# An encoder with a mixture of experts: the put-back of a pair of experts moved behind the next pair's first product, in one-pass parts, with nine places for expert weights

### What is the reference?

```python
def hierarchical_moe(xn, wg, bg, we, be, w1, w3, w2):
    ...
    combine = jnp.sum(jax.nn.one_hot(eid, N_EXPERTS, dtype=jnp.float32) * top_w[..., None], axis=1)
    out = jnp.zeros_like(xf)
    for e in range(N_EXPERTS):
        h = jax.nn.silu(xf @ w1[e]) * (xf @ w3[e])
        out = out + combine[:, e:e + 1] * (h @ w2[e])
    return out.reshape(B, T, D)
```

### What does the change do?

The put-back of a unit is no longer at its end. It runs in the next unit, between the product with w1 and the product with w3; the last one of a layer stands at the layer's end. It multiplies by a 0/1 selection (the sign of the gated one); the gate itself is summed for each row and scales the rows as they leave the banks. The rows are kept as two float32r parts, `y_hi` and the rest `y_lo`, with one matmul for each, both accumulating in one bank. The second half goes to banks 0 and 1, so it no longer waits for the additions of the first half. ScalarE writes both halves of `y_hi`, VectorE both of `y_lo`. Expert tiles go around nine places in a fixed order through the whole stage, the three early ones included, and the loops over pairs are written out on all four engines. The load of the next layer's first weights waits for the last unit's first product alone.

```diff
+N_PHYS = 9
+TILES = 6 * PAIRS
+PHYS_USES = [len(range(i, TILES, N_PHYS)) for i in range(N_PHYS)]
+PHYS_RING = {3 + n: i for n, i in enumerate(sorted(range(4), key=lambda i: LAST_USE[i]))}
+OVER_PHYS = (7, 8, 0)
...
+        selT = nc.alloc_sbuf_tensor_at("selT", [P, T], F32R, offset=nc.sbuf_base - 4 * 4 * T)
+        y_lo = nc.alloc_sbuf_tensor_at("y_lo", [P, D], F32R, offset=nc.sbuf_base - 4 * KD * T)
+        y_hi = nc.alloc_sbuf_tensor_at("y_hi", [P, D], F32R, offset=nc.sbuf_base - 4 * KD * T)
...
-        y_e = zone_t[:, 0:D]
-        selT = zone_y[:, 512:768]
+        gate_scratch = zone_y[:, 1280:1280 + T]
...
+
+        place = [early1[:, :], early2[:, :], early0[:, :]] + [slot(PHYS_RING[i]) for i in range(3, 7)] + [slot(4), slot(5)]
...
+            def load_tile(j, l):
+
+                u, which, item = j // 6, j % 6 // 2, j % 2
+                src = (w1_r, w3_r, w2_r)[which][bass.ds(l * N_EXP + 2 * u + item, 1)].rearrange("o p n -> p (o n)")
+                sp.dma_start(place[j % N_PHYS], src).then_inc(landed_tile[j % N_PHYS], 16)
+
+            def wait_used(which, last):
...
-                        for early_n in (1, 2):
-                            load_early(early_n, l)
+                        for j in range(2):
+                            load_tile(j, l)
                     wait_free(BEFORE[n], l)
                     load(n, l)
                 sp.wait_ge(S["unit_pe"], l * N_UNITS + N_UNITS)
-                load_early(0, l)
-                for i in sorted(range(4), key=lambda i: LAST_USE[i]):
-                    wait_free(LAST_USE[i], l)
-                    load_expert(i // 2, i % 2, l * N_EXP + i % 2)
+                load_tile(2, l)
+                for j in range(3, 7):
+                    wait_free(LAST_USE[PHYS_RING[j]], l)
+                    load_tile(j, l)
                 sp.wait_ge(S["out_pe"], l * 4 + 4)
-                for item in range(2):
-                    load_expert(2, item, l * N_EXP + item)
-
-                for pair in (1, 2):
-                    last = sp.snap(units)
-                    for which in range(3):
-                        items = [i for i in (1, 0) if pair == 1 or not MISSED[2 * which + i]]
-                        if items:
-                            wait_unit(which, last)
-                        for item in items:
-                            loaded = pair + MISSED[2 * which + item]
-                            load_expert(which, item, l * N_EXP + loaded * 2 + item)
-                    sp.reg_add(units, units, 1)
-                with sp.Fori(3, PAIRS) as p:
-                    last = sp.snap(units)
-                    for which in range(3):
-                        wait_unit(which, last)
-                        for item in range(2):
-                            load_expert(which, item, l * N_EXP + p * 2 + item)
-                    sp.reg_add(units, units, 1)
+                for j in range(7, N_PHYS):
+                    load_tile(j, l)
+
+                for j in range(N_PHYS, TILES):
+                    u, which = (j - N_PHYS) // 6, (j - N_PHYS) % 6 // 2
+                    if j == N_PHYS or j % 2 == N_PHYS % 2:
+                        wait_used(which, sp.snap(units) + u)
+                    load_tile(j, l)
+                sp.reg_add(units, units, PAIRS - 1)
...
+                def tiles_of(u, which, k):
+
+                    if u is None:
+                        pe.wait_ge(landed_over[which], (pe.snap(overs) + 1) * 16)
+                        at = [OVER_PHYS[which]]
+                    else:
+                        at = [(6 * u + 2 * which + i) % N_PHYS for i in range(2)]
+                        for i in range(2):
+                            pe.wait_ge(landed_tile[at[i]], (l * PHYS_USES[at[i]] + (6 * u + 2 * which + i) // N_PHYS + 1) * 16)
+                    return [place[i].rearrange("p (k n) -> p k n", k=k) for i in at]
+
+                def hidden(which, u):
+
+                    w = tiles_of(u, which, KD)
+                    o = bank[4 + which]
+                    for k in range(KD):
+                        if u is None:
+                            last = pe.matmul(o[:, :], xgT[:, k, :], w[0][:, k, :], start=(k == 0), stop=(k == KD - 1))
                         else:
...
                             for i in range(2):
+                                last = pe.matmul(o[i * CAP:i * CAP + CAP, :], xgT[:, k, i * CAP:i * CAP + CAP],
+                                                 w[i][:, k, :], start=(k == 0), stop=(k == KD - 1))
+                    last.then_inc(S["m_h"], 1)
...
+                def turn_hidden(r, first):
                     pe.wait_ge(S["m_hid_v"], r + 1)
                     if not first:
-                        pe.wait_ge(S["m_add_v"], r * 4)
+                        pe.wait_ge(S["m_add_v"], pe.snap(put) * 4 + 2)
...
-                    landed_unit(2, r, l, 2)
+                def expert_out(r, u):
+                    w = tiles_of(u, 2, KF)
                     pe.wait_ge(S["m_hT_s"], r + 1)
-                    if not first:
-                        pe.wait_ge(S["m_y_s"], r)
-                        pe.wait_ge(S["m_y_v"], r)
+                    if u != 0:
+                        pe.wait_ge(S["m_y_v"], r * 2)
                     for dh in range(2):
                         for f in range(KF):
-                            if pair:
+                            if u is None:
+                                last = pe.matmul(bank[6 + dh][:, :], hT[:, f, :], w[0][:, f, dh * 512:dh * 512 + 512],
+                                                 start=(f == 0), stop=(f == KF - 1))
+                            else:
                                 for i in range(2):
                                     last = pe.matmul(bank[6 + dh][i * CAP:i * CAP + CAP, :], hT[:, f, i * CAP:i * CAP + CAP],
-                                                     ring_view(4 + i, KF, D)[:, f, dh * 512:dh * 512 + 512],
+                                                     w[i][:, f, dh * 512:dh * 512 + 512],
                                                      start=(f == 0), stop=(f == KF - 1))
-                            else:
-                                last = pe.matmul(bank[6 + dh][:, :], hT[:, f, :],
-                                                 ring_view(4 + f // 2, KF // 2, D)[:, f % 2, dh * 512:dh * 512 + 512],
-                                                 start=(f == 0), stop=(f == KF - 1))
                         last.then_inc(S["m_y"], 1)
 
-                def scatter(r):
-
-                    pe.wait_ge(S["m_selT_s"], r + 1)
+                def put_back():
+
+                    done = pe.snap(put)
+                    pe.wait_ge(S["m_selT_s"], done + 1)
                     for dh in range(2):
-                        pe.wait_ge(S["m_y_v" if dh else "m_y_s"], r + 1)
+                        pe.wait_ge(S["m_y_s"], done * 2 + dh + 1)
+                        pe.wait_ge(S["m_y_v"], done * 2 + dh + 1)
                         for tt in range(TT):
-                            if dh:
-                                pe.wait_ge(S["m_add_v"], r * 4 + tt + 1)
-                            pe.matmul(bank[2 + tt][:, :], selT[:, tt * P:tt * P + P], y_e[:, dh * 512:dh * 512 + 512],
-                                      start=True, stop=True).then_inc(S["m_sc"], 1)
-
-                def unit(r, l, pair, no):
-
-
-                    hidden(r, l, pair, no)
-                    gather(r + l + 1, 0)
-                    turn_hidden(r, l, no == 0)
-                    gather(r + l + 1, 1)
-                    expert_out(r, l, pair, no == 0)
-                    scatter(r)
+                            o = bank[2 + tt if dh == 0 else tt]
+                            pe.matmul(o[:, :], selT[:, tt * P:tt * P + P], y_hi[:, dh * 512:dh * 512 + 512],
+                                      start=True, stop=False)
+                            pe.matmul(o[:, :], selT[:, tt * P:tt * P + P], y_lo[:, dh * 512:dh * 512 + 512],
+                                      start=False, stop=True).then_inc(S["m_sc"], 1)
+
+                def unit(r, u):
+
+                    pe.wait_ge(S["m_xgT_v"], r * 2 + l * 2 + 2)
+                    if u == 0:
+                        pe.wait_ge(S["pos_v"], l + 1)
+                    else:
+                        pe.wait_ge(S["m_hid_v"], r)
+                    hidden(0, u)
+                    if u != 0:
+                        put_back()
+                    hidden(1, u)
+
+                    def free(b):
+                        if u != 0:
+                            pe.wait_ge(S["m_add_v"], pe.snap(put) * 4 + b + 3)
+
+                    gather(r + l + 1, 0, free)
+                    turn_hidden(r, u == 0)
+                    gather(r + l + 1, 1, free)
+                    expert_out(r, u)
+                    if u != 0:
+                        pe.reg_add(put, put, 1)
 
                 g = pe.snap(units) + l
                 for b in range(2):
```

(126 more changed lines are left out.)

### What did one profiled run look like?

The page is one execution under the profiler, slowest core; times in us unless marked ns, Lnnn a source line. Parts: engine busy times, 40 slices in busy tenths (PEclk is TensorE's granted clock), DMA queues, the critical chain, the costliest instruction groups (busy, mean ns, idle before and its releaser), DMA issues.

```text
span 1224.3 us, 18454 instructions
## 1 busy us (share of the span) xinstructions
PE 1157.6 (95%) x6844; PEld 800.6 (65%) x6844; DVE 561.1 (46%) x1008; ACT 365.0 (30%) x669; POOL 80.2 (7%) x72
## 2 busy tenths in 40 slices
PE   4999999999979999999979999999999799999996
PEld 4988888889964444444459888888889744444443
DVE  3487865543553222222255878664534442222223
ACT  4455543323431111111044545523324411111111
POOL 2131110010000000000013211100000000000000
PEclk9999999999989999999989999999999899999999
DMA  9793432326669699999567533322156776999991
GB/s 312 211 303 138 138 138 69 104 79 238 269 274 381 236 410 422 424 426 424 212 233 221 185 138 127 133 85 104 69 217 263 311 312 260 406 426 427 424 425 47
DMA packets 82427, 306.77 MB, mean 251 GB/s; under 512 B 22608, under 2 KB 32912, under 8 KB 69168
## 3 DMA queue, kind: packets, MB, share of 16 engines
q1 hardware_dynamic: 81072, 303.37, 64.2%
q0 software_dynamic: 992, 1.35, 0.6%
q10 hardware_dynamic: 288, 1.05, 0.2%
HBM read 305.33 MB, written 2.95 MB: 252 GB/s over the span
## 4 chain that ended last, share of the span: by engine, by line
PE 83%; DVE 6%; issue 4%; SPq 3%; DMA 2%; ACT 2%; DVEq 0%; ACTq 0%
PE bank L702 25%; PE bank L945 18%; PE bank L976 9%; PE bank L914 6%; PE bank L848 6%; PE bank L993 3%; PE bank L869 3%; SPq L459 2%; PE bank L764 2%; PE bank L820 2%; DMA copies<-in_na_rpb 1%; PE bank L785 1%; PE bank L874 1%; PE bank L950 1%; PE bank L715 1%
## 5 line engine op out<-in xcount | busy, mean ns | idle before, releaser
L1287 DVE TENSOR_TENSOR w_lo<-ring,w_hi 128x1024 fp32r<-128x1024 f32 x148 | 183.7, 1257 | 181.9 <-ACT w_hi L1054 180.8
L702 PE MATMUL bank<-xn_hi,w_hi 128*128 128x256 f32 x832 | 210.9, 291 | 5.7 <-DVE xn_lo L1307 5.7
L945 PE MATMUL bank<-ring,zone_p 128*64 128x512 f32 x928 | 209.4, 594 | 2.1 <-DVE zone_p L1533 2.1
L1054 ACT ACTIVATE w_hi<-ring 128x1024 fp32r<-128x1024 f32 x148 | 154.2, 1057 | 182.5 <-PE bank L702 157.2
L702 PE MATMUL bank<-xn_lo,w_hi 128*128 128x256 f32 x832 | 205.6, 284 | 0.0
L702 PEld LDWEIGHTS bank<-xn_hi,w_hi 128*128 128x128 f32 x832 | 160.4, 193 | 13.9 <-issue 6.8
L702 PEld LDWEIGHTS bank<-xn_lo,w_hi 128*128 128x128 f32 x832 | 160.7, 193 | 0.2
L945 PEld LDWEIGHTS bank<-ring,zone_p 128*64 128x64 f32 x928 | 69.3, 137 | 129.7 <-issue 129.7
L702 PE MATMUL bank<-xn_hi,w_lo 128*128 128x256 f32 x832 | 116.8, 283 | 0.0
L976 PE MATMUL bank<-ring,zone_t 128*64 128x512 f32 x512 | 113.4, 595 | 0.0
L702 PEld LDWEIGHTS bank<-xn_hi,w_lo 128*128 128x128 f32 x832 | 107.5, 192 | 0.0
(11 more groups left out here) (214 smaller groups left out, 1472.4 us busy)
## 6 DMA issues: line engine op xcount, KB each, us to landing
ring<-in_w SPq DMA_DIRECT2D x90, 2048.0 KB, 12.4
ring<-in_w_in SPq DMA_DIRECT2D x32, 2048.0 KB, 8.6
early<-in_w SPq DMA_DIRECT2D x6, 2048.0 KB, 10.1
ring<-in_w_o SPq DMA_DIRECT2D x8, 1024.0 KB, 8.4
ring<-in_w SPq DMA_DIRECT2D x6, 1024.0 KB, 6.8
ring<-in_w_pa SPq DMA_DIRECT2D x2, 2048.0 KB, 7.4
ring<-in_w_pb SPq DMA_DIRECT2D x2, 2048.0 KB, 7.5
zone_b<-copies SPq DMA_DIRECT2D x48, 64.0 KB, 2.7
```

The costliest lines, as they stand in the source:

```text
L702: last = pe.matmul(o, lhs, rhs, start=(first and k == ks[0] and w is w_h and x_ is xn_hi3), stop=(done and low == 1 and k == ks[-1]))
L945: last = pe.matmul(o[i * CAP:i * CAP + CAP, :], xgT[:, k, i * CAP:i * CAP + CAP], w[i][:, k, :], start=(k == 0), stop=(k == KD - 1))
L1054: nc.scalar.activation(part_of(w_hi, n, half), weights_of(n, half), ACT.Copy).then_inc(S["hi_s"], 1)
L1287: V.tensor_tensor(part_of(w_lo, n, half), weights_of(n, half), part_of(w_hi, n, half).bitcast(F32), ALU.subtract).then_inc(S["lo_v"], 1)
```

### How fast was the old version?

| | |
|---|---|
| time, median of 3 runs | 1226.23 us (1224.14 to 1227.42) |
| the profiled execution: own time, span | 1226.01 us, 1224.3 us |
| TensorE busy | 1157.6 us, 95% of the span |
| VectorE, ScalarE busy | 561.1 us (46%), 365.0 us (30%) |
| DMA, whole span | 306.77 MB, 251 GB/s on average |
| put-back (L993) | 136 matmuls, 67.3 us busy: 17 units of 8 |
| first and second product (L945) | 928 matmuls, 209.4 us busy |
| chain that ended last | 83% TensorE, 6% VectorE |

### What happened to the run time?

The edit saved 2.8% of the run time.

The changed kernel takes 1191.83 us (median of 4 runs, 1191.11 to 1193.07), the kernel before 1226.14 us (4 runs): a ratio of 0.9723, with a 95% interval from 0.9706 to 0.9739. The profiled execution has a span of 1191.3 us against 1224.3 us.

The account below looks back on a forecast made before the run. The prediction took TensorE to bound the kernel where the change acts. Taking 2.1 us from each of 15 passages, 32 us in all, with layer ends about even, gave 1194 us, range 1185 to 1207 us.

Parts of the forecast that it names:

- TensorE bounds the stage: Second layer's expert stage: a pair takes 29.59 us with TensorE hardly idle, though DMA's share is 1.00 in later pairs.
- What the put-back would cost: Put-back on TensorE's line: eight one-pass matmuls take 1.9 us, operand changes 0.2 us, in place of 4.27 us; 2.1 us saved.
- What runs beside it: Two copies, two subtractions and four residual additions run on ScalarE and VectorE behind the 7 us product.
- Whether the supply would hold: Expert tiles: nine places bridge 29.5 us of supply against 27.4 us pairs; last tile at 199 us, needed about 209 us.
- The strongest other side: Eight written-out pairs fetched late behind weight queues: 3 us more per pair than saved, near 1240 us; chance of slower 0.05.
- the layers' ends stay even: At each layer's end the last put-back stays exposed, about even with before.
- The sum: 15 passages between units, seven per layer and one to the overflow unit, each lose 2.1 us: 32 us.

### Why the time fell by 34 us, and where the prediction stood

The main cause is that the put-back takes 2.04 us of TensorE's line in place of 4.27 us, fifteen times, on an engine that sets the pace of the expert stages. In the table a passage is the stretch from the put-back's first matmul to the first of the product behind it, and a pair the distance from one pair's first product to the next's; the kernels differ in the put-back, with what feeds and follows it, and in the places for expert tiles. From the second row on the loops are written out:

| put-back | places | put-back's passage | pair | time |
|---|---|---|---|---|
| four passes, own unit's end | six, three early | 4.27 us | 29.59 us | 1226.14 us |
| four passes, own unit's end | nine | 4.26 us | 29.60 us | 1225.14 us |
| four passes, behind the next product | nine | 3.63 us | 28.96 us | 1216.78 us |
| one pass, own unit's end | nine | 2.84 us | 28.16 us | 1203.95 us |
| one pass, behind the next product | six, three early | 2.04 us | 27.4 us, then up to 29.5 us | 1203.59 us |
| one pass, behind the next product | nine | 2.04 us | 27.36 us | 1191.83 us |

- **TensorE bounds the stage.** The prediction read this from a TensorE that hardly idled, while DMA also stood at a share of 1.00. It was right: with nine places and the old put-back the transfers ended earlier, and the kernel took 1225.14 us against 1226.03 us of the kernel before beside it (a ratio of 0.998 to 1.0).
- **What the put-back would cost.** Forecast were 2.1 us saved per passage, from a spacing of 0.12 us for 256 columns doubled to 0.24 us; measured were 2.23 us and 0.23 us. With the rows kept in float32 the moved put-back took 3.63 us, so the one-pass parts make the larger part: 25.0 of the 34.3 us go if they alone are taken back, and 12.1 us if the move alone is. The two don't add up to 34.3 us, since the move is worth less without the one-pass parts: 9.3 us, the ring and the further banks among them. The Trainium skill ("FP8 and Floating Point Precision", section "TensorE Precision Notes") says that true float32 takes four passes through the array. The trace is in line with it: four float32 matmuls took 3.63 us, eight one-pass ones 2.04 us, 0.91 against 0.26 us each with the changes of operand, or 3.6 to 1.
- **What runs beside it.** That the copies, subtractions and additions would hide behind the next product was right: in the changed kernel no wait stands in the put-back between pairs. Left at its unit's end, the same put-back waits 0.55 us for VectorE's subtraction.
- **Whether the supply would hold.** The prediction put the last tile at 199 us into the stage and TensorE's need of it at 209 us. Measured were about 202 and 210 us (1162.6 and 1170.58 against 960.64 us). That nine places bridge the gap was right, and the kernel with six places shows what they are worth: TensorE waited for tiles in the last three passages of each layer and the kernel took 1203.59 us, 11.8 us more. Seven or eight places were not run. The ring is worth 0.9 us by itself and 11.8 us beside the shorter put-back. The Trainium skill ("DMA: Bandwidth & Descriptors", section "Specifications") gives 435 GB/s as the ceiling of the fabric. The trace stays just under it: while TensorE waited for tiles the windows show 424 to 430 GB/s, and no window read here is above 431.
- **The strongest other side** was that written-out pairs would be fetched too late, 3 us a pair. It did not come about: written out, with the old put-back, a pair took 29.60 us where the loop took 29.59 us. Its price was also summed loosely: 1240 us is 3 us a pair on top of the forecast of 1194 us, while 3 us a pair beyond what is saved, as it was put, would come to some 1270 us.
- **The step that was off** is the forecast that the layers' ends stay even. It held in the second layer, which lost 0.1 us. In the first layer the passage to the overflow unit gave 2.5 us in place of 2.1 us and the rest of the end some 1 us. Part of this is a stop of TensorE ahead of the overflow unit: it took 0.6 to 0.8 us in the three kernels with the put-back at its own unit's end, and is in none of the three that have it behind the next product. From the last product to the next norm the first layer became 0.7 us shorter and the second 0.1 us longer. In the second, VectorE's last additions began 0.69 us late; they stand behind the overflow unit that this layer skips, and with the additions ahead of it this delay was gone. The 0.3 us that are left in the first layer were not taken apart.
- **The sum.** The forecast of 32 us was fifteen passages of 2.1 us. In the profiled executions the passages gave 33.7 us and the layers' ends 0.9 us, and 1.7 us went elsewhere, nearly all before the first expert stage, where the kernels scatter by as much. So the spans differ by 33.0 us; the medians differ by 34.3 us.

How much of the 4.27 us the second pair of banks took away alone was not run: every kernel with a moved or a one-pass put-back uses the four banks. The kernel before shows what was there to gain. This is the line on its put-back in the table of TensorE's waits (us in total, times, longest):

```profile
PE bank L993 <- DVE h L1554: 5.3, 15, 0.4
```

The waiting for the additions comes to 5.3 us of idle time in the whole kernel.

### What carries over to other kernels?

Two resources that both stand at full share are told apart by asking which of them still holds finished work: tiles that land well before their product show that the engine sets the pace, and a faster engine then lives on that lead. Reckon the lead over the whole stage before shortening the engine's work: here a third of the gain needed three more places, which by themselves were worth 0.9 us. A short piece of work that ends a unit and waits for two engines in turn costs less behind the next unit's long product: here 2.04 us in place of 2.84 us.

### What was not expected of the hardware?

The supply gave out sooner than the estimate for six places said. It gave them a lead of some 11 us over TensorE and had TensorE wait in the last two pairs of a layer, for 2 to 4 us; TensorE waited in three, and the gap to nine places is 5.3 to 5.4 us per layer in the profiled executions. Read back from the pairs, the lead was about 9 us (an estimate): four passages used up 2.1 us each without a wait, and the fifth 0.8 us more. From then on a pair took 29.4 us, 4.9 us for each of its six tiles, though TensorE's own work takes 27.4 us.

VectorE's last additions of the second layer, which stand behind the overflow unit that this layer skips, began 0.69 us late in the changed kernel, without a wait that the trace shows. Placed ahead of that unit, or in the first layer, where the unit is run, they followed the last subtraction at once.
